# Order of the wide and the short matmuls in a feed-forward up product

## The edit

Within a unit's chunk and column group the short matmul now follows the wide one. Before, all eight wide ones of a unit came first, then its eight short ones. The operands, the shapes, the wait before a unit and the signal after its last matmul are as they were.

```diff
                     for kk in range(UK):
                         k = UK * i + kk
                         for bank, c0 in tiles:
                             pe.matmul(bank.rearrange("p (a t) -> p a t", a=2), w_hi[:, i % SLOTS, kk, c0:c0 + P],
                                       a_both[:, k], start=(k == 0), stop=False)
-                    for kk in range(UK):
-                        k = UK * i + kk
-                        for bank, c0 in tiles:
                             mm = pe.matmul(bank[:, 0:T], w_lo[:, i % SLOTS, kk, c0:c0 + P], a_hi[:, k],
                                            start=False, stop=(k == KC - 1))
                     mm.then_inc(used, 1)
```

## What the kernel has to compute

```python
def conv_ffn(h, rows, cols, w_up, conv_w, conv_b, w_down):
    u = jnp.einsum('btd,df->btf', h, w_up)           # t = 256, d = 2048, f = 2 x 5504
    u_gate, u_val = jnp.split(u, 2, axis=-1)
    g = lax.conv_general_dilated(u_gate.reshape(b, rows, cols, D_FF), ...)   # 3x3, depthwise
    g = g.reshape(b, t, D_FF) + conv_b
    return jnp.einsum('btf,fd->btd', jax.nn.silu(g) * u_val, w_down)
```

## The kernel as it stood

| | us |
|---|---|
| median of three runs | 2075.91 |
| lowest and highest | 2075.24, 2076.01 |
| the profiled execution | 2074.61 |
| its span, first to last instruction | 2072.8 |
| TensorE matmuls busy (PE) | 2050.4 (99%) |
| TensorE weight loads busy (PEld) | 1718.0 (83%) |
| VectorE busy (DVE) | 1652.1 (80%) |
| ScalarE busy (ACT) | 1046.7 (50%) |

### Its profile

The page is one execution under the profiler, slowest core; times in us unless marked ns, Lnnn a source line. Parts: engine busy times, 40 slices in busy tenths (PEclk is TensorE's granted clock), DMA queues, the critical chain, the costliest instruction groups (busy, mean ns, idle before and its releaser), DMA issues.

```text
span 2072.8 us, 27542 instructions
## 1 busy us (share of the span) xinstructions
PE 2050.4 (99%) x10202; PEld 1718.0 (83%) x10202; DVE 1652.1 (80%) x2457; ACT 1046.7 (50%) x1363; POOL 124.7 (6%) x187
## 2 busy tenths in 40 slices
PE   9999999999999999999999999999999999999998
PEld 7888888888887778887888888798888888888886
DVE  7899989788887888887666686579999999875554
ACT  5655446644444445456335554555555555554443
POOL 0011110100002101201000000000000000100000
PEclk9999999999999999999999999999999999999999
DMA  9898889788998999886444346567778776677654
GB/s 318 279 305 281 291 274 297 227 270 290 352 332 290 331 335 377 299 300 189 131 132 115 112 147 234 192 211 235 233 232 258 233 234 223 198 236 236 193 193 138
DMA packets 287968, 505.52 MB, mean 244 GB/s; under 512 B 22970, under 2 KB 114592, under 8 KB 286064
## 3 DMA queue, kind: packets, MB, share of 16 engines
q1 hardware_dynamic: 276896, 468.77, 68.0%
q0 software_dynamic: 10960, 35.31, 6.0%
HBM read 489.30 MB, written 23.88 MB: 248 GB/s over the span
## 4 chain that ended last, share of the span: by engine, by line
PE 52%; DVE 1%; DMA 1%; ACT 0%; issue 0%; ACTq 0%; DVEq 0%
PE gemm_ps L2221 24%; PE ps L2791 7%; PE gemm_ps L2791 7%; PE ps L2796 4%; PE gemm_ps L2796 4%; PE ps L2647 1%; PE gemm_ps L2819 1%; DMA w_raw<-in_w_out_dram 1%; PE ps L2719 0%; PE ps L2670 0%; PE ps L2669 0%; PE gemm_ps L2827 0%; DVE w_lo L1308 0%; PE ps L2613 0%; PE ps L2630 0%; PE ps L2594 0%
## 5 line engine op out<-in xcount | busy, mean ns | idle before, releaser
L1308 DVE TENSOR_TENSOR w_lo<-w_raw,w_hi 128x1024 fp32r<-128x1024 f32 (+1 forms) x688 | 832.1, 1217 | 289.0 <-ACT w_hi L792 285.5
L792 ACT ACTIVATE w_hi<-w_raw 128x1024 fp32r<-128x1024 f32 (+1 forms) x688 | 719.8, 1055 | 633.8 <-PE gemm_ps L2221 267.6
L2221 PE MATMUL gemm_ps<-w_hi,a_both 128*128 128x512 f32 x2880 | 924.5, 395 | 3.7 <-DVE a_both L1348 1.7
L2221 PEld LDWEIGHTS gemm_ps<-w_hi,a_both 128*128 128x128 f32 x2880 | 540.7, 188 | 121.2 <-issue 3.8
L2221 PE MATMUL gemm_ps<-w_lo,a_both 128*128 128x512 f32 x1440 | 561.0, 390 | 0.0
L2221 PEld LDWEIGHTS gemm_ps<-w_lo,a_both 128*128 128x128 f32 x1440 | 270.7, 188 | 54.5 <-issue 1.0
L2791 PE MATMUL ps<-a_both,w_hi 128*128 128x512 f32 x672 | 169.0, 392 | 0.0
L2791 PE MATMUL gemm_ps<-a_both,w_hi 128*128 128x512 f32 x640 | 160.3, 392 | 0.0
L2117 DVE SCALAR_TENSOR_TENSOR acc<-gp,cw,acc 128x256 f32<-128x256 f32 x344 | 151.6, 481 | 7.0 <-ACT acc L1235 3.2
L2791 PEld LDWEIGHTS ps<-a_both,w_hi 128*128 128x128 f32 x672 | 120.6, 189 | 21.3
L2221 PE MATMUL gemm_ps<-w_hi,ft_hi 128*128 128x512 f32 (+1 forms) x351 | 135.1, 385 | 0.0
(11 more groups left out here) (483 smaller groups left out, 1952.5 us busy)
## 6 DMA issues: line engine op xcount, KB each, us to landing
w_raw<-in_w_in_dram SPq DMA_DIRECT2D x336, 512.0 KB, 4.7
w_raw<-in_w_up_dram SPq DMA_DIRECT2D x336, 256.0 KB, 3.2
mraw<-in_w_mod_dram SPq DMA_DIRECT2D x160, 512.0 KB, 6.0
w_raw<-in_w_down_dram SPq DMA_DIRECT2D x84, 512.0 KB, 4.3
w_raw<-in_w_out_dram SPq DMA_DIRECT2D x64, 512.0 KB, 5.5
mraw_ffn<-in_w_mod_dram SPq DMA_DIRECT2D x32, 512.0 KB, 4.7
w_raw<-in_w_up_dram SPq DMA_DIRECT2D x24, 512.0 KB, 5.5
fold_d<-msum POOLq DMA_DIRECT2D x9, 512.0 KB, 6.6
```

The source lines that it names most:

```text
L792: act.activation(w_hi[:, slot, :, 0:n], raw[:, slot, :, 0:n], ACT.Copy).then_inc(hi_done, 1)
L1308: dve.tensor_tensor(w_lo[:, slot, :, 0:n], raw[:, slot, :, 0:n], w_hi[:, slot, :, 0:n].bitcast(F32), ALU.subtract).then_inc(lo_done, 1)
L2221: mm = pe.matmul(out[:, rt, first:first + n], x[:, chunk0 + k, rt * P:(rt + 1) * P], w[:, slot, kk, first:first + n], start=(k == k0 and p ...
```

## Forecast, written ahead of the run

TensorE alone was taken to bound the up product, where 1312 pairs at an unchanged 349 ns make 458 us, the whole stage. With no change in the pair, the forecast was 2075 us, between 2066 and 2082, leaning slightly to faster.

## Measured

The edit hardly moved the run time (+0.27%).

The changed kernel takes 2080.07 us (median of 14 runs), the kernel before, in the same comparison, 2074.77 us: 5.30 us more, a ratio of 1.0027 with a 95% interval of 1.0018 to 1.0035. The change makes the kernel slower by about a quarter of a per cent. The profiled execution took 2079.26 us, its span is 2077.5 us.

The account below looks back on a forecast made before the run.

Parts of the forecast that it names:

- what bounds the stage: Up product, 1370 to 1828 us: TensorE alone sets the time, busy 458.00 of 458.00 us; waits and signals do not move.
- the pair stays at 349 ns: Up product: a wide and a short matmul, 230 and 119 ns, still take 349 ns alternating; 1312 pairs make 458 us.
- the same bank costs nothing: Up product: a short behind a wide in one bank is no dearer; the output projection does likewise at 227 ns.
- 4 us back from fewer bank changes: Up product: if fewer bank changes explain 227 against 230 ns, about 4 us return; chance of faster by over 0.2%: 0.24.
- The named way to a slower time: Up product: slot behind each short cannot hide the next wide's load; some 10 ns a pair, 13 us, 2089 us; slower 0.16.

## Review

### Why the prediction was wrong

**The main cause.** The forecast was no change: 2075 us, between 2066 and 2082, with a chance of 0.60 for within 0.2% and 0.16 for slower. The 2080.07 us lie inside that range, but the kernel became slower by 0.27%. The change adds 4.1 ns to each of 1312 pairs of a wide matmul (512 columns) and a short one (256), 5.38 us in the up product, against 5.30 us measured on the whole. It puts the load of each wide matmul's 128 weight columns under a short one, at every pair in place of every eighth. With only that load halved to 64 columns, the alternating unit of eight pairs fell from 2827 to 2720 ns and became cheaper than runs of eight (2787); with only the short one's load halved it stayed dearer than runs (2773 against 2753). In exchange the change takes the short ones' loads out from under short matmuls, and with either load halved the cheaper order was the one that put the halved load under the short ones. This is the part that the runs show. A halved load also means that the wide matmul uses half of the array's columns and writes 64 partitions in place of 128; no run told these apart from the load. In runs of eight, though, a wide matmul with the halved load was hardly faster, 229.0 against 230.2 ns in the mean, so that narrower weights do not make it cheap by themselves.

**Right: what bounds the stage.** I said that TensorE alone sets the time in the up product and that waits and signals would not move. It idled 0.0 us ahead of these matmuls after the change as before, and the loss lies between their starts.

**Wrong: the pair stays at 349 ns.** This is the step that failed. In the kernel before I divided the length of a run of eight wide matmuls (1.84 us) and of eight short ones (0.95 us) by eight, took the equal shares for the price of each kind of transition, and said that the mixed ones seem no dearer than their neighbours. Start by start the shares are not equal. After a change from short to wide the wide ones took 233, 236, 228, 233 and 231 ns before they settled at 227, so the price of the change lay in the matmuls behind it, not in the intervals at the changes themselves, which looked like their neighbours (227 ns from the last wide to the first short, 120 from the last short to the next wide). Of the 349 ns, 2 were for changes of kind that already stood there: a unit took 17 ns more than the 2776 of the settled paces. After the change a unit took 51 ns more, 6 for each pair, and the pair 353.3 ns.

**Right, and tested: the same bank costs nothing.** I said that a short matmul behind a wide one into its own PSUM bank would be no dearer, as the output projection does the like at 227 ns. With the changed kernel's short matmul sent to another bank the stage took 463.57 us, the same as with its own.

**Wrong: 4 us back from fewer bank changes.** I leaned to faster because this stage's wide matmuls took 230 ns and those of the output projection, with fewer changes of bank, 227. These 3 ns were not the banks but the matmuls behind a change of kind: in the kernel before, the last three wide ones of a run of eight took 226 to 227 ns, though each went to another bank than the one ahead of it. When all matmuls moved 512 columns in the changed order, they took 226 to 227 ns too.

**The named way to a slower time was the right one, and I gave it too little weight.** I wrote that the slot behind a short one, met at every pair, might not hide the wide one's load, and put it at some 10 ns a pair and 2089 us; it is 4.1 ns. That the loads already overlapped at the short ones' pace was no evidence against it: in runs the short ones settled at 120 ns with full loads and at 113 to 114 with halved ones, so that pace already hung on the loads, or on the array columns that they fill. The Trainium skill bears on this in "TensorE: Matmul & The Clock Gate", section "LDWEIGHTS (loading the stationary operand)": a load's time goes by its columns; worked out from its formula, an estimate of 107 ns for 128. The traces agree on the columns, though not on the time: a load is drawn at about 190 ns with 128 columns and about 135 with 64, and the pace of the short ones falls when the loads' columns are halved.

**Open.** The plain form of the cause, a load that does not fit under 256 columns, does not explain all. The lost time does not stand where a load that comes too late for its matmul would put it at first sight: from a short start to the next wide start the mean fell, from 119.1 ns before to 116.9 after, and from a wide start to the next short start it rose from 230.1 to 236.4. With 384 columns in the short matmul the slot is some 60 ns longer, and alternation still cost 39 ns a unit of eight pairs (3306 against 3267 in runs). With both loads halved runs are dearer than alternation (2760 against 2720 ns), which a load that simply fits would not make them. How the load and the lengths act together was not found.

### What to carry to other kernels

Where TensorE is the limit and matmuls of 512 and 256 columns mix, each with a load of 128 columns, longer runs of one length were cheaper here: over the settled paces a unit of sixteen matmuls cost 51 ns more when alternating, 31 in runs of four and 17 in runs of eight. Two equal lengths of 512 cost nothing for the order, but padding the short ones to that length made the kernel 131 us slower. The advice hangs on the loads: with 64 columns in the wide ones' loads alternation was the cheaper order. Before reading a mixed sequence's price from an average, look at the start-to-start times one by one, as a switch can be paid for by the matmuls behind it. A short matmul whose pace falls when the loads have fewer columns (120 to 113 ns here) is the one to watch: see which load each order puts under it.

### What the runs showed of the hardware

- The pattern is exact: in the alternating kernel the wide ones repeat 236, 233, 241 ns and the short ones 113, 117, 120 over three pairs, to within a nanosecond, and two kernels that differ in their banks had the same stage time, 463.57 us.
- In the traces before and after, each of the 2624 weight loads of this stage starts 2 to 5 ns behind the start of the matmul ahead of its own, so here loads run one matmul ahead and no further. The Trainium skill says in "TensorE: Matmul & The Clock Gate", under "Step-by-step: what each phase is for", that the next weights load while the matmul runs, from a read port of their own, without taking read bandwidth from it. The overlap agrees; whether it is free is less clear here: with the wide one's load at 128 columns, halving the load that runs under a 512-column matmul took the alternating pair from 353 to 347 ns (the halved load also leaves half of that matmul's array columns unused).
- With the wide load at 64 columns, the alternating pair settled at 227 and 113 ns whether the short one's load had 64 columns or 128: 340 ns, less than the runs of eight gave with any of the loads (344 ns a pair at the least).
